# Two causal depthwise convolutions as TensorE products over packed taps and channels

## What was changed

For the width-4 convolution, four groups of 32 channels are each copied four times by DMA, shifted by 0 to 3 tokens, so that 128 partitions hold 4 taps times 32 channels; a 128x32 weight, made on the host, then gives the 32 channels of one group in one product. The samples' old states are put beside the copies by one ScalarE instruction. ScalarE no longer builds `diag`, but issues 8 of the 16 copies; SyncE issues the others, and the gate folds are put ahead of the convolution. For the width-31 convolution the same is done with 8 products per group and plane, each for 4 taps, accumulated in PSUM; the products stand between query and key products, ScalarE evicts them with the bias, and VectorE's taps go. The copies of branch A and their weights are issued by SyncE ahead of weight unit 9 and unit 7. The load of the sample memory `Cs` is put behind the width-4 convolution, and the memset of ones in `v1` behind the width-31 one.

```diff
+QUADS, QW = 4, 32
+REPS = QUADS * QUADS
+REACH = TP + 4 * 7
...
+            def conv_a_weights(l):
+
+                sp.wait_ge(S["norm_ps"], 2 * l + 1)
+                sp.dma_start(conv_a_w[:, :, :, :, :], a["conv_a"][l]).then_inc(S["rep_a"], 16)
+
+            def shifted_a(l):
+
+                sp.wait_ge(S["apad_done"], l + 1)
+                for g in range(QUADS):
+                    for j in range(QUADS):
+                        sp.dma_start(rep_a[QW * j:QW * (j + 1), g, :, :], apad[QW * g:QW * (g + 1), :, j:j + REACH]).then_inc(S["rep_a"], 16)
+
+            def shifted_b(l):
+
+                sp.wait_ge(free[1], freed(20 * l + 1))
+                for g in range(2):
+                    for j in range(QUADS):
+                        n = T if j == QUADS - 1 else TP
+                        sp.dma_start(rep_b[QW * j:QW * (j + 1), g, :, 0:n], xbp[QW * g:QW * (g + 1), :, j:j + n]).then_inc(S["rep_b"], 16)
...
+                for l in range(DEPTH):
+                    if u == FIRST_UNIT[20 * l] + 7:
+                        conv_a_weights(l)
+                    if u == FIRST_UNIT[20 * l] + 9:
+                        shifted_a(l)
+                        shifted_b(l)
...
-            def conv(b, i, weights, src, state):
-
-                o = bank(b + i, T)
-                pe.matmul(o, diag[:, weights + 3, :], src[:, i, 3:3 + T], start=True, stop=False)
-                for j in range(3):
-                    pe.matmul(o[:, 0:TP], diag[:, weights + j, :], src[:, i, j:j + TP], start=False, stop=False)
-                    last = pe.matmul(o[:, TP:T], diag[:, weights + j, :], state[:, j, :], start=False, stop=(j == 2))
-                return last
...
             def conv_b(l):
-                pe.wait_ge(free[1], freed(20 * l + 1))
-                pe.wait_ge(S["diag_b"], l + 1)
+                pe.wait_ge(S["rep_b"], 16 * REPS * (l + 1))
+                pe.wait_ge(S["gw_done"], 2 * l + 1)
                 for i in range(H):
                     if i == 3:
-                        pe.wait_ge(S["gw_done"], l + 1)
-                    last = conv(4, i, 4 * i, xbp, B_(l, 7, i, 24).rearrange("p (b k) -> p k b", k=3))
-                    if i < 2:
-                        fold_gates(l, i)
+                        pe.wait_ge(S["gw_done"], 2 * (l + 1))
+                    for g in range(QUADS):
+                        last = pe.matmul(ps[QW * g:QW * (g + 1), 4 + i, 0:T], conv_b_w[:, g, i, :], rep_b[:, g, i, :], start=True, stop=True)
                 last.then_inc(S["cb_ps"], 1)
+
+            def conv_a(l):
+
+                pe.wait_ge(S["rep_a"], 16 * (REPS + 1) * (l + 1))
+                for i in range(2):
+                    for m in range(8):
+                        for g in range(QUADS):
+                            last = pe.matmul(ps[QW * g:QW * (g + 1), 6 + i, 0:TP], conv_a_w[:, i, m, g, :], rep_a[:, g, i, 4 * m:4 * m + TP],
+                                             start=(m == 0), stop=(m == 7))
+                    last.then_inc(S["conv_a_ps"], 1)
...
                 last.then_inc(S["q_ps"], 1)
+                conv_a(l)
                 pe.wait_ge(S["gate_f"], 3 * (l + 1))
                 for h in range(H):
+                    if h == 2:
+                        pe.wait_ge(S["conv_a_done"], 3 * (l + 1))
                     last = pe.matmul(bank(4 + h, T), wq[:, 1, h, :], cb[:, h, :], start=True, stop=True)
...
                 group(20 * l + 2, nhi, nlo, (0,))
+                fold_gates(l)
                 conv_b(l)
                 group(20 * l + 2, nhi, nlo, (1,))
...
-                for i in range(H):
-                    for j in range(CB):
-                        last = act.activation(diag[:, 4 * i + j, :], ident[:, :], ACT.Copy, scale=B_(l, j, i))
-                last.then_inc(S["diag_b"], 1)
+                    act.wait_ge(S["pads"], PADS * l + 2)
+                act.activation(rep_b[0:3 * QW, :, :, TP:T], old_b[0:3 * QW, l, :, :].rearrange("p (g i) b -> p g i b", g=QUADS), ACT.Copy).then_inc(S["gw_done"], 1)
+                act.wait_ge(free[1], freed(20 * l + 1))
+                for g in range(2, QUADS):
+                    for j in range(QUADS):
+                        n = T if j == QUADS - 1 else TP
+                        act.dma_start(rep_b[QW * j:QW * (j + 1), g, :, 0:n], xbp[QW * g:QW * (g + 1), :, j:j + n]).then_inc(S["rep_b"], 16)
...
+                act.wait_ge(S["conv_a_ps"], 2 * (l + 1))
+                for i in range(2):
+                    act.activation(ac[:, i, 0:TP], ps[:, 6 + i, 0:TP], ACT.Identity, bias=A_(l, 31, i)).then_inc(S["conv_a_done"], 1)
                 act.wait_ge(S["k_ps"], l + 1)
...
-                conv_a_taps(0)
                 dve.wait_ge(used, U + 6)
...
-                conv_a_taps(1)
                 dve.wait_ge(S["E_done"], l + 1)
...
                 pool.wait_ge(S["apad_done"], l + 1)
-                pool.dma_start(Cs[:, :, :, :], a["state_c"][l]).then_inc(S["cs_in"], 16)
                 pool.dma_start(out["new_a"][l], apad[:, :, 256:294]).then_inc(S["stored"], 16)
                 pool.wait_ge(S["cb_ps"], l + 1)
+                pool.dma_start(Cs[:, :, :, :], a["state_c"][l]).then_inc(S["cs_in"], 16)
```

More of the change, by code:

```diff
@@ L40 @@
 NEG = -1.0e30
-RA, RB, RC, RN = 34, 31, 40, 5
+RA, RB, RC, RN = 34, 3, 40, 5
 PN0 = 0
@@ L125 @@
 FOLD0 = T
-TAPS = (0, 26, 31)
+QUADS, QW = 4, 32
+REPS = QUADS * QUADS
+REACH = TP + 4 * 7
 ROUND, ROWS = (3, 3, 2), 72
-PRM_DMAS, MIX_DMAS, STORES = 5, 4, 7
+PRM_DMAS, MIX_DMAS, STORES, PADS = 6, 5, 7, 9
 def build(nc, a, out):
@@ L156, in build @@
         prmB = sb("prmB", [P, 4, 2 * RB])
+        old_b = sb("old_b", [P, 2, QUADS * H, NB])
         SA = sb("SA", [P, 2, 2 * NB * 30])
@@ L180, in build @@
         qT = sb("qT", [P, H, T], where=mix)
+        with ExitStack() as early:
+            conv_a_w = sb("conv_a_w", [P, 2, 8, QUADS, QW], where=early)
         kT = sb("kT", [P, H, T], where=mix)
@@ L193, in build @@
         with ExitStack() as early:
-            diag = sb("diag", [P, 16, P], where=early)
+            rep_a = sb("rep_a", [P, QUADS, 2, REACH], where=early)
+            conv_b_w = sb("conv_b_w", [P, QUADS, H, QW], where=early)
         ktok = sb("ktok", [P, 3, H * P], where=mix)
@@ L199, in build @@
         E = sb("E", [P, H, 384], where=mix)
+        with ExitStack() as early:
+            rep_b = sb("rep_b", [P, QUADS, H, T], where=early)
         Cs = sb("Cs", [P, H, NB, P + 1], where=mix)
@@ L299, in build @@
             "pads", "mix_w", "ga_in", "sga_done", "apad_done", "gg_in", "gg_done", "sz_done",
-            "diag_b", "cb_ps", "cb_done", "xcv_done", "v1_ones", "conv_a_done",
+            "cb_ps", "rep_a", "rep_b", "conv_a_ps", "cb_done", "xcv_done", "conv_a_done",
             "fold_ps", "gw_done", "wk_scaled", "ri_ps", "ri_done", "rg_act", "rg_dve", "rg_sqrt", "rg_done",
@@ L312, in build @@
             "silu_done", "hhi_done", "hlo_done",
-            "moe_const", "router_in", "router_w", "lg_ps", "top_done", "gate_exp", "route_done", "rk_ps", "rounds", "tT_ps", "ms_done",
+            "moe_const", "router_in", "router_w", "lg_ps", "top_done", "gate_exp", "route_done", "rk_ps", "rounds", "tT_ps",
             "row_out", "col_ps", "col_done", "filled", "xn_done", "xtok_done", "off_done", "sel_done", "xe0_ps", "scattered", "fin_gain", "pickT_ps", "pickT_out", "last_y", "last_ps",
@@ L400, in parameters @@
                 for dst, src in ((prm[:, PA0:PEND], a["columns"][:, PA0:PEND]), (prmB[:, :, :], a["columns_b"]), (SA[:, :, :], a["state_a"]),
-                                 (m0[:, :, :], a["state_m"]), (bg[:, :, :], a["gate_bias"])):
+                                 (old_b[:, :, :, :], a["state_b"]), (m0[:, :, :], a["state_m"]), (bg[:, :, :], a["gate_bias"])):
                     sp.dma_start(dst, src).then_inc(S["prm_in"], 16)
@@ L408, in mixer_weights @@
                     sp.wait_ge(free[1], freed(19))
-                for dst, src in ((wq[:, :, :, :], a["w_heads"][l]), (wt, a["w_turned"][l]), (wg[:, :, :], a["w_gates"][l]), (wr[:, :, :, :], a["w_blocks"][l])):
+                for dst, src in ((wq[:, :, :, :], a["w_heads"][l]), (wt, a["w_turned"][l]), (wg[:, :, :], a["w_gates"][l]), (wr[:, :, :, :], a["w_blocks"][l]),
+                                 (conv_b_w[:, :, :, :], a["conv_b"][l])):
                     sp.dma_start(dst, src).then_inc(S["mix_w"], 16)
+            def conv_a_weights(l):
[12 more added lines that the diff above has]
+                        sp.dma_start(rep_b[QW * j:QW * (j + 1), g, :, 0:n], xbp[QW * g:QW * (g + 1), :, j:j + n]).then_inc(S["rep_b"], 16)
             mixer_weights_before = {FIRST_UNIT[0] + 6: 0, FIRST_UNIT[20] + 6: 1}
@@ L577, in fold_gates @@
-            def fold_gates(l, part):
+            def fold_gates(l):
                 fold = lambda c: ps[:, 7, FOLD0 + 2 * H * c:FOLD0 + 2 * H * (c + 1)]
-                if part == 0:
-                    pe.wait_ge(S["mix_w"], 16 * MIX_DMAS * (l + 1))
```

(54 more changed lines are left out.)

## What the kernel has to compute

```python
def token_mixers(h, st, p, l):
    u = h @ p['w_in'][l]
    xa, ga, xb, zb, xc, gc = jnp.split(u, SPLITS, axis=-1)
    a = xa * jax.nn.sigmoid(ga)
    a, new_buf_a = causal_dwconv(a, buf_a, p['conv_a_w'][l], p['conv_a_b'][l])     # width 31
    a_out = jax.nn.silu(group_layernorm(a, p['ln_a_g'][l], p['ln_a_b'][l], G_A))
    cb, new_buf_b = causal_dwconv(xb, buf_b, p['conv_b_w'][l], p['conv_b_b'][l])   # width 4
    cb = jax.nn.silu(cb)
    q = headwise(cb, p['w_q'][l])
    k = headwise(cb, p['w_k'][l]) * (DH_B ** -0.5)
    v = headwise(xb, p['w_v'][l])
...
    xcv, new_buf_c = causal_dwconv(xc, buf_c, p['conv_c_w'][l], p['conv_c_b'][l])
...
    y = jnp.concatenate([a_out, b_out, c_out], axis=-1) @ p['w_out'][l]
```

## The kernel as it stood

| | |
|---|---|
| time, median of 3 | 882.97 us |
| span of the profiled execution | 880.4 us |
| TensorE (PE) busy | 854.6 us, 97% |
| VectorE (DVE) busy | 706.1 us, 80% |
| ScalarE (ACT) busy | 568.3 us, 65% |
| chain that ended last | PE 87%, ACT 6%, DVE 5%, issue 2% |
| HBM read, written | 215.01 MB, 25.51 MB |

### One profiled run, no edit

How to read it: one execution, slowest core, us unless ns; L and a number is a source line. 1 busy time by engine, 2 the same in 40 slices (tenths; PEclk the granted TensorE clock), 3 DMA queues, 4 the chain that set the end, 5 groups by cost and what they waited for, 6 DMA issues and landing times.

```text
span 880.4 us, 14105 instructions
## 1 busy us (share of the span) xinstructions
PE 854.6 (97%) x5418; PEld 764.0 (87%) x5418; DVE 706.1 (80%) x905; ACT 568.3 (65%) x673; POOL 48.3 (5%) x99
## 2 busy tenths in 40 slices
PE   9997999999999999997999999999999999999995
PEld 8985999999999999976997788878788888888783
DVE  6997978556656447998988988888888988888888
ACT  7458876434434337379855777786877778777863
POOL 2000013000000000010102000000000000000031
PEclk9998899999999999998999999999999999999998
DMA  9920138998355557610355899999999999999981
GB/s 355 416 76 1 67 139 307 395 422 314 119 172 212 174 185 280 240 50 1 117 232 212 332 360 412 415 398 377 366 402 355 389 362 397 369 390 369 372 312 73
DMA packets 40008, 240.74 MB, mean 273 GB/s; under 512 B 5032, under 2 KB 5384, under 8 KB 19328
## 3 DMA queue, kind: packets, MB, share of 16 engines
q1 hardware_dynamic: 32864, 209.09, 61.9%
q0 software_dynamic: 5936, 27.19, 8.1%
q10 hardware_dynamic: 1152, 3.69, 1.0%
HBM read 215.01 MB, written 25.51 MB: 273 GB/s over the span
## 4 chain that ended last, share of the span: by engine, by line
PE 87%; ACT 6%; DVE 5%; issue 2%; POOL 0%; DVEq 0%; POOLq 0%; ACTq 0%
PE ps L532 11%; PE ps L533 11%; PE ps L534 11%; PE ps L859 9%; PE ps L861 9%; PE ps L860 9%; PE ps L875 4%; PE ps L873 4%; PE ps L874 4%; PE ps L573 1%; PE ps L881 1%; PE ps L546 1%; DVE xtok L1954 1%; PE ps L609 1%; ACT whi L988 1%
## 5 line engine op out<-in xcount | busy, mean ns | idle before, releaser
L1751 DVE TENSOR_TENSOR elow<-raw,whi 128x2048 fp32r<-128x2048 f32 (+1 forms) x126 | 262.0, 2110 | 29.6 <-ACT whi L1243 28.7
L1243 ACT ACTIVATE whi<-raw 128x2048 fp32r<-128x2048 f32 (+1 forms) x144 | 250.3, 1783 | 45.0 <-PE ps L875 18.7
L988 ACT ACTIVATE whi<-raw 128x2048 fp32r<-128x2048 f32 (+1 forms) x58 | 105.7, 1825 | 107.0 <-PE ps L534 106.9
L343 DVE TENSOR_TENSOR low<-raw,whi 128x2048 fp32r<-128x2048 f32 (+2 forms) x66 | 131.6, 1996 | 41.3 <-ACT whi L988 41.0
L532 PE MATMUL ps<-nhi,whi 128*128 128x264 f32 x528 | 151.5, 287 | 1.9 <-issue 1.1
L533 PE MATMUL ps<-nlo,whi 128*128 128x264 f32 x528 | 150.3, 285 | 0.0
L534 PE MATMUL ps<-nhi,low 128*128 128x264 f32 x528 | 149.7, 283 | 0.0
L859 PE MATMUL ps<-whi,ehi 128*128 128x512 f32 (+1 forms) x384 | 146.5, 382 | 0.8 <-DVE low L1751 0.3
L861 PE MATMUL ps<-whi,elo 128*128 128x512 f32 (+1 forms) x384 | 144.4, 376 | 0.0
L860 PE MATMUL ps<-elow,ehi 128*128 128x512 f32 (+1 forms) x336 | 126.1, 375 | 0.0
L532 PEld LDWEIGHTS ps<-nhi,whi 128*128 128x128 f32 x528 | 99.5, 188 | 3.2 <-issue 1.9
(11 more groups left out here) (411 smaller groups left out, 1457.4 us busy)
## 6 DMA issues: line engine op xcount, KB each, us to landing
raw<-in_w_experts SPq DMA_DIRECT2D x104, 1024.0 KB, 7.2
raw<-in_w_dense SPq DMA_DIRECT2D x53, 1024.0 KB, 5.2
raw<-in_w_experts SPq DMA_DIRECT2D x32, 768.0 KB, 6.9
xs<-zero POOLq DMA_DIRECT2D x5, 2560.0 KB, 34.0
Cs<-in_state_c POOLq DMA_DIRECT2D x2, 2064.0 KB, 10.9
out_new_s<-Cs POOLq DMA_DIRECT2D x2, 2064.0 KB, 8.6
raw<-in_w_dense SPq DMA_DIRECT2D x8, 512.0 KB, 3.5
raw<-in_w_experts SPq DMA_DIRECT2D x8, 512.0 KB, 6.9
```

What stands on the lines that cost most here:

```text
L343: return engine.tensor_tensor(low[:, u % NRAW, part], raw[:, u % NRAW, part], whi[:, u % NHI, part].bitcast(F32), ALU.subtract)
L988: act.activation(whi[:, u % NHI, 0:n], raw[:, u % NRAW, 0:n], ACT.Copy).then_inc(hi_done, 1)
L1243: act.activation(high_slot(odd, c)[:, 0:kt * w], raw[:, c % NRAW, 0:kt * w], ACT.Copy).then_inc(hi_done, 1)
L1751: dve.tensor_tensor(low_slot(it, odd, c)[:, part], raw[:, c % NRAW, part], high_slot(odd, c)[:, part].bitcast(F32), ALU.subtract).then_inc ...
```

## Timing with the edit

Run time went up by 2.7%.

The changed kernel takes 905.93 us (median of 4 runs, 904.26 to 906.50), the kernel before 882.65 us beside it: a ratio of 1.0271, 95% interval [1.0247, 1.0296], 23.3 us more. The profiled execution has a span of 902.5 us.

What follows compares the result with a forecast made beforehand. The prediction took the chain through TensorE's width-4 convolution, gate products and ScalarE's work as the bound, not VectorE: two layers of about +7.5 us, zero and +1, less 2 us, make +15 us, so 898 us, range 886 to 911.

Steps and rivals of the forecast that it cites:

- VectorE's taps, 58 us, are worth almost nothing: Width-31 convolution on VectorE: removing 120 instructions of 480 ns, some 58 us, gains almost nothing, as the end doesn't wait for them.
- the 2 us that the forecast had set for waits that vanish: Whole kernel: 2 us taken off the sum of added time, for waits that vanish.
- Width-31 products, 6 to 9 us per layer, all on the path: TensorE between query and key products: 64 products of 256 columns, estimated 7 to 10 us, put 6 to 9 us per layer on path.
- as the forecast took from another line: TensorE products into four 32-row groups overlapped before: 43 records of 129 columns in 1.67 us, 39 ns each.
- Width-4 products gain nothing, as their copies land at 50 to 51 us: Width-4 convolution, layer 0: products wait for copies, start near 50 or 51 us, end at about 53; gain about zero.
- the 11.8 us of a small store: Landing time of a small store issued in the stretch where the copies leave, cited for busy queues.
- the term that was mis-sized: TensorE idle some 7 us waiting for width-4 copies: 1 us per layer added for lower clock, the convolution's gain about zero.
- The lower clock after the wait: TensorE, idle some 7 us before the width-4 products, then runs at lower clock: 1 us per layer added.
- The other side, 879 us, if the copies land by 44 us: Width-4 part gains 7.5 us per layer, freed VectorE pulls the key stage in a little: 879 us; any faster outcome 0.11.

## Looking back

### Why the prediction was right, and where the size came from

The kernel became 2.7% slower, 905.93 us beside 882.65. The main cause: the width-31 products, 7.04 us per layer, were put into TensorE's stream between queries and keys, where everything behind them waits, while the VectorE work that they replace was not waited for. With this half of the change alone the kernel took 1.0149 of the time before, 13 us more (interval 10 to 16). The second cause: the shifted copies for the width-4 products arrive late, so that TensorE stands idle 12.67 us in layer 0 and 9.34 in layer 1. At the first gate product, which comes behind these width-4 products, the changed kernel is 6.6 us late in layer 0 and loses another 4.1 us in layer 1.

- **VectorE's taps, 58 us, are worth almost nothing.** Held. Their durations overlap, so they were 47.8 us of busy time and not 58; but no piece of the chain of the kernel before is VectorE's from 38 to 100 us and from 360 to 430 us, where they run. The two layers' products take 14.1 us and that half of the change alone cost 13 us, between 10 and 16; the 2 us that the forecast had set for waits that vanish fit, and so does nothing at all.
- **Width-31 products, 6 to 9 us per layer, all on the path.** Held: 7.04 us, 64 products at 110 ns each. A product of 256 columns in the width-4 convolution of the kernel before has two records that take 0.43 to 0.53 us together, and the gate products with weights of 36 columns, which stand alone, take 0.46 us each (16 records in 3.68 us). So the weights' small width doesn't make the 110 ns; the four 32-column groups do overlap, as the forecast took from another line. The Trainium skill, "TensorEngine Tiling (Array Packing)", Key Properties, says that different tiles can load weights and multiply in parallel; the trace agrees.
- **Width-4 products gain nothing, as their copies land at 50 to 51 us.** Held for this half alone: products start at 48.30, end at 52.05 where the old ones ended at 52.55, and the kernel took 1.0019 [0.9999, 1.0038]. The landing was in part luck. The forecast let the copies leave near 39.5 us and gave them the 11.8 us of a small store. The input was there at 35.8 us, and with this half alone the first copies left at 35.4; one took 2.9 to 7.2 us to land, and issuing all of them took 6 us. And the store had been issued right behind the 2 MB load of `Cs` on the same queue:

```profile
31.97 0.58 POOL L2044 DMA_DIRECT2D Cs<-in_state_c  x1 [24.30 <-DVE apad L1526]
32.54 0.74 POOL L2045 DMA_DIRECT2D out_new_a<-apad  x1
```

In the changed kernel, where that load comes later, the same store took 5.9 us.

- **The same in the whole change.** Here it failed: the products start at 54.56 and end at 58.31 us. This is the term that was mis-sized. It was set at 1 us per layer, for the clock only, and measured, with the clock, 6.6 us in layer 0 and 4.1 in layer 1. The forecast treated the two sets of copies apart; they share queues. With the width-4 copies issued first, the whole kernel took 1.0199; with the 1 MB load of the width-31 weights also put behind them, 1.0171, which is what the two halves make alone. So the queues cost 1%, about 9 us, and the forecast was 8 us short. Of the two steps the first, 0.7%, is clear of the noise; the second, 0.3%, is not by the time, but in the traces the width-4 products of layer 0 start at 48.49 and not at 53.16 us.
- **What in the queues.** An unused 1 MB load, added to the width-4 change alone, moved the start of its products in layer 0 from 48.30 to 52.58 us. Keeping the width-31 copies back until the width-4 ones had landed, but with that load ahead, gave 52.56. The sixteen width-31 copies ahead on SyncE cost 2.0 us in layer 0 beyond that, and in layer 1 the wait is 9.34 us with them ahead and 5.44 with them behind.
- **The lower clock after the wait.** Right in kind: after 12.67 us without products, and after 6.15 us with the width-4 change alone, the granted clock is 0.50 (1.2 GHz) and the width-4 products take 3.75 us; with dummy products in the wait they take 1.99. By the traces the lower clock cost 2.5 us per layer up to the first gate product, where 1 was set. The whole kernel's time shows it less well: 1.0238 with the dummy products against 1.0271, 2.9 us, within the noise of the two.
- **The other side, 879 us, if the copies land by 44 us.** They never did; the earliest start seen in layer 0 is 48.3. The way past them was not an earlier copy but other work in between: with the width-4 products behind the group's second unit and the width-31 taps left on VectorE in pieces of 14, 6, 5 and 6, the kernel took 873.43 us, 0.9922 [0.9900, 0.9944] of the kernel before. With diagonal matrices in the same order, and taps in pieces of 9, 7, 5 and 10, it took 1.0078, with packed ones and the same pieces 0.9959. No run put the width-31 products into a stretch where TensorE waits; whether they would cost less there stays open.

### What to carry to other kernels

Work on an engine that is 80% busy may cost nothing, and moving it onto the engine that the chain runs through can cost nearly all of its new time, even if that is three times shorter (14.1 us for 47.8 here); ask first where the chain runs at that place. Operands that a DMA makes on the chip can come late (here the last of sixteen copies landed 12.5 us after their input was there, from 35.8 to 48.3 us, with nothing else of the change in the queues), so give the consumer something else to do in between, and look at what stands ahead of those copies in the queues, down to loads that are only wanted later. When such a gap closes, look again for the next bound: here it was the very taps that had been free before.

### What the runs showed of the hardware that was not expected

The copies from SBUF to SBUF, in rows of 1 to 1.1 KB, ran at half the rate of the weight loads, with the DMA engines as busy (shares of 0.98 and 1.02). The kernel after from 44 to 54 us, and the kernel before from 16 to 38 us, when weights are loaded:

```profile
DMA packets 2247, 2.15 MB, mean 215 GB/s; under 512 B 297, under 2 KB 2234, under 8 KB 2234
```

```profile
DMA packets 1495, 9.29 MB, mean 422 GB/s; under 512 B 289, under 2 KB 289, under 8 KB 675
```

215 against 422 GB/s; whether the size of the rows or the source in SBUF makes it was not tried. Half of the width-4 copies were issued by ScalarE and half by SyncE. With the width-4 change alone, from 42 to 48 us, when both had issued all of theirs, the rate was 229 GB/s. The Trainium skill, "Trainium Kernel Development and Optimization", Key Constraints, says that the queues of the issuing engines run on the same 16 DMA engines and that several issuers save only issue time; the trace agrees.

An issue on SyncE took about 0.6 us whether it carried 36, 71 or 128 KB into 32 partitions, while that of a 1 MB weight load took 0.33 us in the same run. The lines of the kernel after (ns, minimum, median, maximum):

```profile
L1104 ACTq DMA_DIRECT2D rep_b<-xbp x16: 607/921/1469, 36.1 to 375.7; - x16
L439 SPq DMA_DIRECT2D rep_b<-xbp x16: 596/607/1127, 46.9 to 382.3; - x16
```

```profile
L424 SPq DMA_DIRECT2D conv_a_w<-in_conv_a x2: 328/328/328, 19.0 to 353.3; - x2
```

So 24 small copies hold SyncE for some 20 us (31.14 to 51.35 us), in which it issues nothing else.
